# Sixteen meta tokens projected in four column groups of the array, and an earlier load of the convolution's bias

## The chip, the cores and the metric

One Trainium2 chip, eight cores. Each core runs the same program on one of the eight sequences of the batch; the cores exchange nothing. The metric is the device time in microseconds of the slowest core. On each core TensorE (PE) multiplies matrices into PSUM, ScalarE (ACT) and VectorE (DVE) move and transform data, GpSimd (POOL) makes constants and issues some of the DMAs, and SyncE (SP) issues the others. A PE product is a pair: a load of the stationary operand (the profile's PEld) and a matmul that streams the moving operand past it.

## The reference

A block with two branches for 2048 tokens of width 2048 per sequence. Sixteen learned meta tokens stand ahead of the sequence; both branches are causal, so the meta tokens act as the history of the first tokens, and their own outputs are dropped.

```
h = concatenate([meta (16 rows), x (2048 rows)])
xn = rmsnorm(h)
v, g, z_c, u, z_s, gl_c, gl_s = split(xn @ w_in)
a   = v * sigmoid(g)
y_c = silu(layernorm(causal_depthwise_conv(a, 31 taps) + dw_b)) * silu(z_c)
y_s = gelu(s5_scan(u));  y_s = y_s * sigmoid(y_s @ w_glu + b_glu) * silu(z_s)
h   = h + (sigmoid(gl_c + b) * (y_c @ w_conv) + sigmoid(gl_s + b) * (y_s @ w_ssm)) @ w_out
out = rmsnorm(h)[16:]
```

For the meta tokens only u, v and g are needed (1024 columns each): u starts the scan, v and g start the convolution's window of 31 taps.

## The kernel before

The program is written for all engines at once: a small scheduler (class Sched) notes for each operation which buffers it reads and writes, and puts semaphore waits in where another engine, or a DMA, must be done. The order on each engine is the order in which the code calls the operations; nothing is reordered later. Buffers that share a place in SBUF are tracked by their address ranges, so a write to a reused place waits for the last readers of what lay there. A few DMAs are held back to a given PE event by the code.

The stages, in order:

- Tokens are loaded in 16 tiles of 128 and the 16 meta tokens as a tile of their own (load_x, through three buffers xt), normalised (norm: ACT and DVE into xs), transposed on PE (trans) into XM (16 blocks k of 128 channels, all tokens) and XMM (the same for the meta tokens, 16 columns a block).
- u is projected with the weights wu in two halves nb of 512 columns (uproj). For a tile of tokens, 16 pairs over k accumulate a 128x512 bank. For the meta tokens the same 16 pairs have 16 stationary columns, and the bank has 16 rows; ACT copies them to UM. umeta then spreads UM over partitions by a product with selector tables SEL8, and DVE masks and sums the result (ut, utr).
- The scan over 64 groups runs on ACT, DVE and PE, with half units of gate projections (wr) between its steps on PE.
- g and v are projected with wb in two halves each (tok_unit, v_unit, with a meta unit ahead of each half): meta_unit(0) writes tanh of g to VM, meta_unit(1) multiplies v to it. ameta spreads VM by SEL16, as umeta does UM.
- The convolution is a product with banded weight tables wc that DVE builds (build_wc). The first blocks have one unit of other work between two steps (conv_block and fillg). DVE adds the bias tile dwb, the 1024 values of dw_b in all partitions, as it evicts the convolution's banks into co. The load of dwb follows ameta in the code; dwb, VM and the earlier tables lw begin at the same address, LWOFF.
- The branches' gates and output projections, and the last projection with the final norm, fill the rest on PE.

PSUM has eight banks, which the units use in turn. Names in the rows: ps is PSUM, xm and xmm are XM and XMM, wu, wb, wr are weights, um and vm are UM and VM, sel the selector tables.

Of the kernel before, what the change touches and what calls it, by code (L numbers as in the profile page):

```python
# [8 lines left out]
F32 = mybir.dt.float32  # L9
BF16 = mybir.dt.bfloat16  # L10
I32 = mybir.dt.int32
# [145 lines left out]
def build():  # L157
# [32 lines left out]
    with es:  # L190
# [65 lines left out]
        def mm(out_, lhsT, rhs, start, stop, r=(), w=(), signal=False):  # L256
            return S.op("pe", lambda e: e.matmul(out_, lhsT, rhs, start=start, stop=stop), r, w, signal=signal)  # L257

        def tr(out_, in_, idn, r=(), w=(), signal=False):
            return S.op("pe", lambda e: e.transpose(out_, in_, idn), r, w, signal=signal)  # L260

# [6 lines left out]
        def const(name, shape, dt):  # L268
            nb = esz[dt]
            for s_ in shape[1:]:  # L270
                nb *= s_
            t = T(name, shape, dt, coff[0])
            coff[0] += (nb + 31) // 32 * 32
            assert coff[0] <= XM0
            return t, t.buf()

        IDP, IDPb = const("idp", [128, 240], BF16)
        PERM, PERMb = const("perm", [128, 128], BF16)
        IOT, IOTb = const("iot", [128, NCH], F32)
        PRM, PRMb = const("prm", [128, PRW], F32)  # L280
        R8, R8b = const("r8", [128, 64], F32)
# [3 lines left out]
        MK8, MK8b = const("mk8", [128, 8], F32)  # L285
        MK8H, MK8Hb = const("mk8h", [128, 8], BF16)
        SGN, SGNb = const("sgn", [128, 1], F32)
        SEL8, SEL8b = const("sel8", [16, 2, 128], BF16)
        SEL16, SEL16b = const("sel16", [16, 128], BF16)
        UGM, UGMb = const("ugm", [128, 64, 2], BF16)  # L290
        AGM, AGMb = const("agm", [128, 128], BF16)
        BGH, BGHb = const("bgh", [128, 32], F32)
# [27 lines left out]
        XSb = [t.buf() for t in XS]  # L320
        GF = T("gf", [128, 2048], F32, D0 + 57344)
        GFb = GF.buf()
        UM = T("um", [16, 1024], BF16, D0 + 65536)
        UMb = UM.buf()
        UT = T("ut", [128, 32, 16], F32, D0 + 65536 + 2048)
        UTb = UT.buf()
        XT = [T(f"xt{i}", [128, 2048], F32, D0 + 69632 + 8192 * i) for i in range(3)]
# [90 lines left out]
        def uproj(i, nb):  # L418
            t = seq[i]
            bk = 4 + ub[0] % 4  # L420
            ub[0] += 1
            n = 16 if t == "m" else 128
            for k in range(16):
                mm(ps[bk][0:n, :], XMM.ap[:, k, :] if t == "m" else xmt(t, k), WU[nb].ap[:, k, :], k == 0, k == 15,
                   r=(XMMb if t == "m" else XMB[t], WUB[nb][k // 4]), w=(PB[bk],), signal=(k == 15))
            if t == "m":
                cp("act", UM.ap[:, nb * 512:(nb + 1) * 512], ps[bk][0:16, :], r=(PB[bk],), a=(UMb,))
                return
            act(U.ap[:, nb * 32:(nb + 1) * 32, t // 8, t % 8, :],
                ps[bk].rearrange("p (g h) -> p g h", h=16), AF.Copy,  # L430
                r=(PB[bk],), a=tuple(UB[nb * 8:nb * 8 + 8]))
# [19 lines left out]
        def consts():  # L451
            def iota(ap, pat, base, cm, b, dt_ok=True):
                S.op("pool", lambda e: e.iota(ap, pat, base=base, channel_multiplier=cm,
                                              allow_small_or_imprecise_dtypes=True), w=(b,))

            iota(IOT.ap, [[1, NCH]], 0, 0, IOTb)
            iota(JJ.ap[:, 0:8], [[-1, 8]], 7, 0, JJb)
            iota(JJ.ap[:, 8:16], [[1, 8]], 1, 0, JJb)
            S.op("pool", lambda e: e.memset(HPI.ap, PI / 2.0), w=(HPIb,))
            v = io[:, 0:128]  # L460
            iota(v, [[1, 128]], 0, -1, SMPb)
            v2 = io[:, 128:256]
# [12 lines left out]
            ts(io[:, 0:1], io[:, 0:1], 64.0, None, ALU.is_lt, r=(SMPb,), w=(SMPb,))  # L475
            ts(SGN.ap, io[:, 0:1], 2.0, -1.0, ALU.mult, ALU.add, r=(SMPb,), w=(SGNb,))
            for par in range(2):
                iota(v, [[1, 8], [0, 16]], 8 * par, -1, SMPb)
                ts(SEL8.ap[:, par, :], v[0:16, :], 0.0, None, ALU.is_equal, r=(SMPb,), a=(SEL8b,))
            iota(v, [[1, 16], [0, 8]], 0, -1, SMPb)  # L480
            ts(SEL16.ap, v[0:16, :], 0.0, None, ALU.is_equal, r=(SMPb,), w=(SEL16b,))

        def params():
            P = PRM.ap
# [462 lines left out]
        def av(nb, j):  # L947
            return A.ap[:, nb * 64:(nb + 1) * 64, j, :]

        VM = T("vm", [16, 2, 1024], BF16, LWOFF)  # L950
        VMb = VM.buf()

        def meta_unit(which, wt, wb_, nb, bk):
            for k in range(16):
                mm(ps[bk][0:16, :], XMM.ap[:, k, :], wt.ap[:, k, :], k == 0, k == 15, r=(XMMb, wb_), w=(PB[bk],),
                   signal=(k == 15))
            dst = VM.ap[:, which, nb * 512:(nb + 1) * 512]
            if which == 0:
                act(dst, ps[bk][0:16, :], AF.Tanh, scale=0.5, r=(PB[bk],), a=(VMb,))
            else:  # L960
                stt(dst, VM.ap[:, 0, nb * 512:(nb + 1) * 512], 1.0, ps[bk][0:16, :], ALU.add, ALU.mult,
                    r=(PB[bk], VMb), w=(VMb,))

        casts = [("w", 0, i) for i in range(10)] + [("o", n, h) for n in range(4) for h in range(2)]
        casts += [("w", 1, i) for i in range(10)]
# [74 lines left out]
        def ameta():  # L1040
            for nb in range(2):
                bk = 2 * nb
                mm(ps[bk], SEL16.ap, VM.ap[:, 1, nb * 512:(nb + 1) * 512], True, True, r=(SEL16b, VMb),
                   w=(PB[bk],), signal=True)
# [86 lines left out]

        load_wtc(0)
        load_wtc(1)
        meta_unit(1, WB[2], WBb[2], 0, nb8())
        for j in range(NTILE):
            v_unit(0, j, nb8())
# [40 lines left out]

        fillg(1)
        ameta()
        dma("sp", DWB.ap, dw_b.partition_broadcast(128), dsrc(), w=(DWBb,))  # L1180
        build_wc(1, 0)
        build_wc(1, 1)
        conv_tr(0, 0)
# [360 lines left out]
```

How the kernel before makes its waits and increments, by code:

```python
    def emit(self, name, e):  # L146
        for waits, fn, sig in self.eng[name]["insts"]:
            for sem, v in waits:
                e.wait_ge(sem, v)
            if fn is None:
                continue
            ins = fn(e)
            if sig is not None:
                ins.then_inc(sig[0], sig[1])
```

## Time and profile before

| | |
|---|---|
| median of three runs | 1871.41 us (1695.3 to 2025.17) |
| profiled execution | 1696.1 us |
| its span on the slowest core | 1694.5 us (cores: 1686.1 to 1694.5) |
| PE busy | 97% of the span |
| granted clock of PE, mean of the cores | 0.995 to 0.998 |
| DVE, ACT, POOL busy | 43%, 30%, 4% |

The span goes from the first to the last instruction of a core. The profiled execution is one execution of the program, and the rows below are those of its slowest core. Busy time of PE counts a matmul from its start to its modelled end, and matmuls overlap, so a full PE says that work was always in flight and not that each matmul was as short as it could be. The granted clock is a share of 2.4 GHz; a stretch between one half and one holds both levels, 1.2 and 2.4 GHz.

### The profile page before, as it was taken

How to read it: one execution, taken by the hardware profiler on the slowest of the kernel's cores; microseconds unless marked ns; L12 is line 12 of the kernel's file. 1: busy time of each engine (PE TensorE's matmuls, PEld its weight loads, DVE VectorE, ACT ScalarE, POOL GpSimd, SP SyncE). 2: the span in 40 equal slices, each digit the busy share in tenths (PEclk: the TensorE clock that was granted, in tenths of full speed). 3: DMA queues.
4: the chain of work that ended last, by engine and by line, in shares of the span. 5: the costliest groups of instructions: out<-in, count | busy, mean ns of one | idle time of the engine just before them, and what ended most of it. 6: DMA issues, size and time to landing. Idle time of an engine off the chain costs nothing.

```text
span 1694.5 us, 22937 instructions; the slowest of 8 cores (1686.1 to 1694.5 us)
## 1 busy us (share of the span) xinstructions
PE 1649.5 (97%) x8974; PEld 799.3 (47%) x8974; DVE 728.1 (43%) x1116; ACT 513.7 (30%) x739; POOL 60.5 (4%) x129
## 2 busy tenths in 40 slices
PE   5999999999999999999999999999999999999998
PEld 3544555555554444455554444444444444444443
DVE  4672788788830003375724311111111337543333
ACT  4753677777731110013321611111111000021111
POOL 1000000000000001000000000000000000000000
PEclk9999999999999999999999999999999999999999
DMA  9813122323257224992141303022221435454443
GB/s 227 227 63 50 47 67 58 81 57 78 54 113 137 50 38 55 116 113 48 27 92 31 57 13 63 1 38 38 38 38 38 139 116 182 162 184 149 149 150 124
DMA packets 33468, 148.58 MB, mean 88 GB/s; under 512 B 3969, under 2 KB 7169, under 8 KB 24193
## 3 DMA queue, kind: packets, MB, share of 16 engines
q0 software_dynamic: 13456, 58.20, 22.4%
q1 hardware_dynamic: 19906, 88.91, 15.1%
q8 instruction: 73, 1.20, 0.3%
q14 instruction: 33, 0.27, 0.1%
HBM read 178.03 MB, written 40.89 MB: 129 GB/s over the span
## 4 chain that ended last, share of the span: by engine, by line
PE 91%; ACT 4%; DMA 4%; issue 1%; DVE 1%; POOL 0%; DVEq 0%; ACTq 0%; SPq 0%; POOLq 0%
PE ps L257 89%; PE ps L260 2%; DMA wu<-wu 2%; ACT cs L229 1%; DMA dwb<-dw_b 1%; DMA xt<-x 1%; ACT L229 1%; ACT yc L229 0%; ACT wv L229 0%; ACT gst L229 0%; DVE xs L245 0%; ACT tt L229 0%; ACT xs L231 0%; DVE h L245 0%; POOL wu L263 0%
## 5 line engine op out<-in xcount | busy, mean ns | idle before, releaser
L257 PE MATMUL ps<-xm,wr 128*128 128x512 bf16 x1280 | 296.1, 379 | 1.6 <-ACT gst L229 1.6
L257 PE MATMUL ps<-wb,xm 128*128 128x512 bf16 x1024 | 226.6, 382 | 0.0
L257 PE MATMUL ps<-xm,zr 128*128 128x512 bf16 x1024 | 223.0, 379 | 0.0
L257 PE MATMUL ps<-wo,m 128*128 128x512 bf16 x1024 | 221.2, 379 | 0.0
L257 PEld LDWEIGHTS ps<-xm,wr 128*128 128x128 bf16 x1280 | 119.8, 98 | 129.5 <-issue 4.9
L257 PE MATMUL ps<-xm,gr 128*128 128x512 bf16 x768 | 169.7, 379 | 0.0
L257 PEld LDWEIGHTS ps<-wo,m 128*128 128x128 bf16 x1024 | 100.2, 98 | 120.8
L257 PEld LDWEIGHTS ps<-wb,xm 128*128 128x128 bf16 x1024 | 100.1, 99 | 120.2 <-issue 5.2
L257 PEld LDWEIGHTS ps<-xm,zr 128*128 128x128 bf16 x1024 | 99.7, 98 | 118.2
L231 ACT ACTIVATE jk<-h 128x2048 bf16<-128x2048 f32 (+1 forms) x19 | 31.2, 1641 | 324.8 <-DVE h L245 324.8
L257 PE MATMUL ps<-wu,xm 128*128 128x512 bf16 x512 | 116.8, 386 | 8.1 <-DMA wu<-wu 4.6
L257 PEld LDWEIGHTS ps<-xm,gr 128*128 128x128 bf16 x768 | 75.2, 98 | 90.6
L245 DVE SCALAR_TENSOR_TENSOR ma<-tmp,ps 128x512 f32<-128x512 bf16 x48 | 33.0, 687 | 197.0 <-PE ps L257 197.0
L229 ACT ACTIVATE tmp<-ps,bgh 128x512 bf16<-128x512 f32 x48 | 33.0, 687 | 212.3 <-PE ps L257 212.3
L229 ACT ACTIVATE tmp<-ps 128x512 bf16<-128x512 f32 x64 | 38.2, 597 | 173.2 <-PE ps L257 173.2
L245 DVE SCALAR_TENSOR_TENSOR h<-ps,x 128x512 f32<-128x512 f32 x64 | 43.6, 689 | 99.4 <-PE ps L257 82.9
L257 PEld LDWEIGHTS ps<-wu,xm 128*128 128x128 bf16 x512 | 49.7, 99 | 66.7 <-issue 12.8
L229 ACT ACTIVATE gst<-ps,bgh 128x512 bf16<-128x512 f32 x80 | 54.7, 683 | 82.4 <-PE ps L257 81.5
L257 PE MATMUL ps<-ys,mv 128*128 128x512 bf16 x320 | 69.2, 379 | 0.0
L257 PE MATMUL ps<-yc,mv 128*128 128x512 bf16 x320 | 69.2, 379 | 0.0
L245 DVE SCALAR_TENSOR_TENSOR vm<-vm,ps 16x512 bf16<-16x512 bf16 x2 | 1.4, 675 | 139.5 <-PE ps L257 139.5
L235 DVE TENSOR_TENSOR yc<-yc,tmp 128x512 bf16<-128x512 bf16 x32 | 13.6, 426 | 107.5 <-ACT tmp L229 107.5
(168 smaller groups left out, 1722.5 us busy)
## 6 DMA issues: line engine op xcount, KB each, us to landing
xt<-x SPq DMA_DIRECT2D x16, 1024.0 KB, 8.5
x<-x SPq DMA_DIRECT2D x16, 1024.0 KB, 6.9
out<-h SPq DMA_DIRECT2D x15, 1024.0 KB, 4.7
wr<-wm POOLq DMA_DIRECT2D x20, 512.0 KB, 7.8
gscr<-gst SPq DMA_DIRECT2D x20, 512.0 KB, 7.5
gr<-gscr SPq DMA_DIRECT2D x20, 512.0 KB, 3.4
wob<-wo POOLq DMA_DIRECT2D x8, 1024.0 KB, 24.1
zr<-wm POOLq DMA_DIRECT2D x16, 512.0 KB, 6.1
```

The lines of the kernel that those rows point to most:

```text
L229: return S.op("act", lambda e: e.activation(out=out_, in_=in_, func=func, bias=bias, scale=scale), r, w, a)
L231: return S.op("act", lambda e: e.activation(out=out_, in_=in_, func=func, bias=bias, scale=scale, accum_out=accum), r, w, a)
L235: return S.op(eng, lambda e: e.tensor_tensor(out=out_, in0=in0, in1=in1, op=op), r, w, a)
L245: return S.op("dve", lambda e: e.scalar_tensor_tensor(out=out_, in0=in0, scalar=scalar, in1=in1, op0=op0, op1=op1), r, w, a)
L257: return S.op("pe", lambda e: e.matmul(out_, lhsT, rhs, start=start, stop=stop), r, w, signal=signal)
L260: return S.op("pe", lambda e: e.transpose(out_, in_, idn), r, w, signal=signal)
```

## The change

Each meta unit is cut into four column groups of the array. Where a unit had 16 pairs (16 stationary columns, 512 moving columns), it has 64: for each k, the same 16 stationary columns are loaded into column group q = 0 to 3, which starts at array column 32q, and 128 of the 512 moving columns are streamed past it. Group q writes rows 32q to 32q + 15 of the bank, 128 columns wide. Each eviction becomes four, one for each group.

UM and VM have 128 partitions now, with each quarter of the columns at its own partitions and zeros elsewhere, which POOL writes once; the selector tables have 128 rows, made with one more constant (PM32, the partition number modulo 32). VM has become two tiles that lie apart, one in the place of the constant iot, one 4096 bytes behind LWOFF. The load of dwb is called before the first half of v.

```
+        def mmt(out_, lhsT, rhs, start, stop, pos, r=(), w=(), signal=False):
+            return S.op("pe", lambda e: e.matmul(out_, lhsT, rhs, start=start, stop=stop, tile_position=pos), r, w,
+                        signal=signal)
+
+        def meta_mm(w_, wbufs, bk):
+            for k in range(16):
+                for q in range(4):
+                    mmt(ps[bk][32 * q:32 * q + 16, 0:128], XMM.ap[:, k, :], w_.ap[:, k, q * 128:(q + 1) * 128],
+                        k == 0, k == 15, (0, 32 * q), r=(XMMb, wbufs(k)), w=(PB[bk],), signal=(k == 15 and q == 3))
+
+        def quarters(bk):
+            return [(slice(32 * q, 32 * q + 16), ps[bk][32 * q:32 * q + 16, 0:128]) for q in range(4)]
...
-        UM = T("um", [16, 1024], BF16, D0 + 65536)
+        UM = T("um", [128, 1024], BF16, D0 + 65536)
         UMb = UM.buf()
+        S.op("pool", lambda e: e.memset(UM.ap, 0.0), w=(UMb,))
...
+            if t == "m":
+                meta_mm(WU[nb], lambda k: WUB[nb][k // 4], bk)
+                for rows, src in quarters(bk):
+                    cp("act", UM.ap[rows, cols(nb, rows)], src, r=(PB[bk],), a=(UMb,))
+                return
...
-            iota(v, [[1, 16], [0, 8]], 0, -1, SMPb)
-            ts(SEL16.ap, v[0:16, :], 0.0, None, ALU.is_equal, r=(SMPb,), w=(SEL16b,))
+            iota(v, [[1, 16], [0, 8]], 0, 0, SMPb)
+            ts(SEL16.ap, v, PM32.ap, None, ALU.is_equal, r=(SMPb, PM32b), w=(SEL16b,))
...
-        VM = T("vm", [16, 2, 1024], BF16, LWOFF)
-        VMb = VM.buf()
+        VM = [T("vm0", [128, 512], BF16, IOTOFF), T("vm1", [128, 512], BF16, LWOFF + 4096)]
+        VMb = [t.buf() for t in VM]
+        for i in range(2):
+            S.op("pool", lambda e, i=i: e.memset(VM[i].ap, 0.0), w=(VMb[i],))
...
+            meta_mm(wt, lambda k: wb_, bk)
+            for rows, src in quarters(bk):
+                dst = VM[nb].ap[rows, cols(0, rows)]
+                if which == 0:
+                    act(dst, src, AF.Tanh, scale=0.5, r=(PB[bk],), a=(VMb[nb],))
+                else:
+                    stt(dst, dst, 1.0, src, ALU.add, ALU.mult, r=(PB[bk],), w=(VMb[nb],))
...
         load_wtc(1)
+        dma("sp", DWB.ap, dw_b.partition_broadcast(128), dsrc(), w=(DWBb,))
         meta_unit(1, WB[2], WBb[2], 0, nb8())
...
         ameta()
-        dma("sp", DWB.ap, dw_b.partition_broadcast(128), dsrc(), w=(DWBb,))
```

On PE, from the last gate unit of the scan's stage (wr) to the first transposes for the convolution (a), the order before; wb_91 and wb_92 are the halves of g, wb_93 and wb_94 those of v:

```order
L257 MATMUL ps<-xm_66,wr_49_91 128x512 x64
L257 MATMUL ps<-wb_91_133,xmm_67 16x512 x16
L257 MATMUL ps<-wb_91_133,xm_66 128x512 x256
L257 MATMUL ps<-wb_92_134,xmm_67 16x512 x16
L257 MATMUL ps<-wb_92_134,xm_66 128x512 x256
L257 MATMUL ps<-wb_93_135,xmm_67 16x512 x16
L257 MATMUL ps<-wb_93_135,xm_66 128x512 x256
L257 MATMUL ps<-wb_94_136,xmm_67 16x512 x16
L257 MATMUL ps<-wb_94_136,xm_66 128x512 x16
L257 MATMUL ps<-vm_139,sel_13_55 128x512 x2
L260 MATMUL ps<-idp_43,a_137 128x128 x16
```

And the same place of PE after, where the names count one or two further (wb_92 is the first half of g) and L260 is the line of the new helper:

```order
L257 MATMUL ps<-xm_67,wr_50_92 128x512 x64
L260 MATMUL ps<-wb_92_134,xmm_68 16x128 x64
L257 MATMUL ps<-wb_92_134,xm_67 128x512 x256
L260 MATMUL ps<-wb_93_135,xmm_68 16x128 x64
L257 MATMUL ps<-wb_93_135,xm_67 128x512 x256
L260 MATMUL ps<-wb_94_136,xmm_68 16x128 x64
L257 MATMUL ps<-wb_94_136,xm_67 128x512 x256
L260 MATMUL ps<-wb_95_137,xmm_68 16x128 x64
L257 MATMUL ps<-wb_95_137,xm_67 128x512 x16
L257 MATMUL ps<-vm_98_140,sel_13_55 128x512
L257 MATMUL ps<-vm_99_141,sel_13_55 128x512
```

No unit has moved: each meta unit stands where it stood, with 64 narrow pairs for 16 wide ones.

In SP's queue, which issues DMAs in order, the load of dwb before, behind the last stores of gates (gscr) and ahead of the first loads for the output stage (gr, mv), with its waits:

```order
L263 DMA gscr<-gst_50_92 128x2048 [waits s_act]
L263 DMA gscr<-gst_51_93 128x2048 [waits s_act]
L263 DMA dwb_154<-dw_b 128x1024 [waits s_dve,s_pe]
L263 DMA gr_123_165<-gscr 128x2048 [waits s_pe]
L263 DMA mv_141_183<-wmb 128x1024 [waits s_pe,d28]
```

And SP's queue after, at the same place:

```order
L279 DMA gscr<-gst_51_93 128x2048 [waits s_act]
L279 DMA gscr<-gst_52_94 128x2048 [waits s_act]
L279 DMA dwb_156<-dw_b 128x1024
L279 DMA gr_125_167<-gscr 128x2048 [waits s_pe]
L279 DMA mv_143_185<-wmb 128x1024 [waits s_pe,d28]
```

The load keeps its place in the queue and loses both waits, the one for DVE and the one for PE.

## Rows read from the trace of the kernel before

**Rows 1.** The page: its head, PE's busy time, the chain by engine.

```profile
span 1694.5 us, 22937 instructions; the slowest of 8 cores (1686.1 to 1694.5 us)
PE 1649.5 (97%) x8974; PEld 799.3 (47%) x8974; DVE 728.1 (43%) x1116; ACT 513.7 (30%) x739; POOL 60.5 (4%) x129
PE 91%; ACT 4%; DMA 4%; issue 1%; DVE 1%; POOL 0%; DVEq 0%; ACTq 0%; SPq 0%; POOLq 0%
```

**Rows 2.** The tile xmm: engine, operation, count, duration in ns (least, median, most).

```profile
L257 PE MATMUL ps<-wb,xmm x64: 379/379/383, 516.6 to 696.6; 128*16 128x512 bf16 x64
L257 PE MATMUL ps<-wu,xmm x32: 379/379/383, 57.2 to 113.1; 128*16 128x512 bf16 x32
```

**Rows 3.** The chain in order of time: start us, length us, what.

```profile
3.31 28.93 DMA wu<-wu
...
502.88 198.20 PE ps L257 x914
...
949.17 0.89 PE ps L260 x16
...
968.48 718.31 PE ps L257 x3328
```

**Rows 4.** Timeline 510 to 526: start, length, engine, line, operation, [idle before <-releaser].

```profile
509.63 7.07 PE L257 MATMUL ps<-xm,wr 128*128 128x512 bf16 x32
...
516.63 3.62 PE L257 MATMUL ps<-wb,xmm 128*16 128x512 bf16 x16
...
517.55 0.32 SPq L263 DMA_DIRECT2D gscr<-gst  x1
...
520.18 6.00 PE L257 MATMUL ps<-wb,xm 128*128 128x512 bf16 x27
```

**Rows 5.** Timeline of PE, 219.8 to 223.5.

```profile
220.87 0.24 PE L257 MATMUL ps<-cm,wt 128*128 128x16 bf16 x4 [0.30 <-ACT wv L229]
220.97 1.89 PE L257 MATMUL ps<-xm,wr 128*128 128x512 bf16 x8
```

**Rows 6.** Timeline around the two units with wu, 50 to 122.

```profile
61.92 1.91 ACT L231 ACTIVATE xs<-xt 128x2048 bf16<-128x2048 f32 x1 [3.54 <-DMA xt<-x]
...
64.13 0.56 ACT L250 CAST um<-ps 16x512 bf16<-16x512 f32 x1
...
67.09 1.05 PE L260 MATMUL ps<-idp,xs 128*128 128x128 bf16 x16 [1.81 <-DVE xs L245]
...
117.83 0.68 DVE L235 TENSOR_TENSOR ut<-ps,mk 128x512 f32<-128x512 f32 x1
...
119.11 3.18 PE L257 MATMUL ps<-wu,xm 128*128 128x512 bf16 x14
```

**Rows 7.** The tile dwb: its load, DVE's wait for it, time to landing.

```profile
L263 SPq DMA_DIRECT2D dwb<-dw_b x1: 333/333/333, 701.2 to 701.2; - x1
...
  DMA dwb<-dw_b: 9.3, 1
...
DMA to landing us min/median/max: 19.9/19.9/19.9
```

**Rows 8.** Timeline of PE, 700 to 728.

```profile
718.01 0.83 PE L257 MATMUL ps<-wc,ag 128*128 128x128 bf16 x12
721.96 1.44 PE L257 MATMUL ps<-wc,ag 128*128 128x128 bf16 x12 [3.12 <-DVE co L235]
723.19 4.57 PE L257 MATMUL ps<-wb,xm 128*128 128x512 bf16 x16
```

**Rows 9.** Stretches: busy time of each engine, granted clock of PE, DMA share, GB/s.

```profile
66.00:68.00 2.00, 0.91 (x17) 0.94 (x18) 1.66 (x3) 1.91 (x4) 0.00 (x0) 1.00 1.02 180
...
720.00:725.00 5.00, 3.04 (x17) 1.98 (x18) 3.88 (x3) 0.00 (x0) 0.00 (x0) 0.67 1.03 104
```

**Rows 10.** Timeline of POOL, 0 to 18.

```profile
3.82 0.14 POOL L739 MEMSET magic<- 128x1 f32 x1
3.87 0.40 POOL L453 IOTA iot<- 128x258 f32 x1
```

More of the change, by code:

```diff
@@ L257, in mm, with cols @@
             return S.op("pe", lambda e: e.matmul(out_, lhsT, rhs, start=start, stop=stop), r, w, signal=signal)
+        def mmt(out_, lhsT, rhs, start, stop, pos, r=(), w=(), signal=False):
[6 more added lines that the diff above has]
+                        k == 0, k == 15, (0, 32 * q), r=(XMMb, wbufs(k)), w=(PB[bk],), signal=(k == 15 and q == 3))
+        def cols(nb, rows):
+            return slice(nb * 512 + 4 * rows.start, nb * 512 + 4 * rows.start + 128)
+        def quarters(bk):
+            return [(slice(32 * q, 32 * q + 16), ps[bk][32 * q:32 * q + 16, 0:128]) for q in range(4)]
         def tr(out_, in_, idn, r=(), w=(), signal=False):
@@ L278, in build @@
         PERM, PERMb = const("perm", [128, 128], BF16)
+        IOTOFF = coff[0]
         IOT, IOTb = const("iot", [128, NCH], F32)
@@ L287, in build @@
         SGN, SGNb = const("sgn", [128, 1], F32)
-        SEL8, SEL8b = const("sel8", [16, 2, 128], BF16)
-        SEL16, SEL16b = const("sel16", [16, 128], BF16)
+        SEL8, SEL8b = const("sel8", [128, 2, 128], BF16)
+        SEL16, SEL16b = const("sel16", [128, 128], BF16)
+        PM32, PM32b = const("pm32", [128, 1], F32)
         UGM, UGMb = const("ugm", [128, 64, 2], BF16)
@@ L421, in uproj @@
             ub[0] += 1
-            n = 16 if t == "m" else 128
-            for k in range(16):
[L424 to L428, printed above, removed]
+            if t == "m":
[3 more added lines that the diff above has]
+                return
+            for k in range(16):
+                mm(ps[bk], xmt(t, k), WU[nb].ap[:, k, :], k == 0, k == 15,
+                   r=(XMB[t], WUB[nb][k // 4]), w=(PB[bk],), signal=(k == 15))
             act(U.ap[:, nb * 32:(nb + 1) * 32, t // 8, t % 8, :],
@@ L476, in consts @@
             ts(SGN.ap, io[:, 0:1], 2.0, -1.0, ALU.mult, ALU.add, r=(SMPb,), w=(SGNb,))
+            vi = io[:, 0:1].bitcast(I32)
+            iota(vi, [[0, 1]], 0, 1, SMPb)
+            ts(vi, vi, 31, None, ALU.bitwise_and, r=(SMPb,), w=(SMPb,))
+            cp("dve", PM32.ap, vi, r=(SMPb,), w=(PM32b,))
             for par in range(2):
-                iota(v, [[1, 8], [0, 16]], 8 * par, -1, SMPb)
-                ts(SEL8.ap[:, par, :], v[0:16, :], 0.0, None, ALU.is_equal, r=(SMPb,), a=(SEL8b,))
-            iota(v, [[1, 16], [0, 8]], 0, -1, SMPb)
-            ts(SEL16.ap, v[0:16, :], 0.0, None, ALU.is_equal, r=(SMPb,), w=(SEL16b,))
+                iota(v, [[1, 8], [0, 16]], 8 * par, 0, SMPb)
+                ts(SEL8.ap[:, par, :], v, PM32.ap, None, ALU.is_equal, r=(SMPb, PM32b), a=(SEL8b,))
+            iota(v, [[1, 16], [0, 8]], 0, 0, SMPb)
+            ts(SEL16.ap, v, PM32.ap, None, ALU.is_equal, r=(SMPb, PM32b), w=(SEL16b,))
         def params():
@@ L948, in av @@
             return A.ap[:, nb * 64:(nb + 1) * 64, j, :]
-        VM = T("vm", [16, 2, 1024], BF16, LWOFF)
-        VMb = VM.buf()
+        VM = [T("vm0", [128, 512], BF16, IOTOFF), T("vm1", [128, 512], BF16, LWOFF + 4096)]
+        VMb = [t.buf() for t in VM]
+        for i in range(2):
+            S.op("pool", lambda e, i=i: e.memset(VM[i].ap, 0.0), w=(VMb[i],))
         def meta_unit(which, wt, wb_, nb, bk):
[L954 to L962, printed above, removed]
+            meta_mm(wt, lambda k: wb_, bk)
[5 more added lines that the diff above has]
+                    stt(dst, dst, 1.0, src, ALU.add, ALU.mult, r=(PB[bk],), w=(VMb[nb],))
         casts = [("w", 0, i) for i in range(10)] + [("o", n, h) for n in range(4) for h in range(2)]
@@ L1042, in ameta @@
                 bk = 2 * nb
-                mm(ps[bk], SEL16.ap, VM.ap[:, 1, nb * 512:(nb + 1) * 512], True, True, r=(SEL16b, VMb),
+                mm(ps[bk], SEL16.ap, VM[nb].ap, True, True, r=(SEL16b, VMb[nb]),
                    w=(PB[bk],), signal=True)
```

## The prediction

> **What bounds the kernel now.** I read the page first: TensorE (PE) is busy for 97% of the span and 91% of the chain that ended last runs over it [rows 1]. PE executes in program order, so a microsecond taken out of its stream shortens the run wherever PE is itself the late one; where PE waits for something else in the same stretch, the wait grows instead. So the second reading is the chain in order of time: where it runs on PE without a break, and where it leaves PE. It is one unbroken PE piece from 968 us to nearly the end [rows 3], PE with short visits to ScalarE (ACT) before that, and it leaves PE for DMA at the start and once at 701 us, for the load of the convolution's bias. The third is the timeline around the pieces that the change touches.
>
> The profiled execution took 1696.1 us, of which 1694.5 are its span; the sum is made against 1696.1. The median shown, 1871.4, belongs to three runs between 1695.3 and 2025.2; the profile shows nothing of what the longer ones spent more, so the forecast is for an execution like the profiled one.
>
> **The meta units, price of a pair.** There are six units with the 16 meta tokens as weights, two with wu and four with wb, 96 pairs of weight load and matmul in all [rows 2]. A 512-column pair costs 718.31 / 3328 = 215.8 ns [rows 3], so 16 of them 3.45 us. Start to start the unit at 516.63 takes 3.55 us, and the 32 pairs ahead of it 7.00 instead of 6.91 [rows 4]: entering and leaving the 16-column shape costs 0.09 to 0.10 us each way. These two switches are there before and after, and cancel.
>
> After the change a unit is 64 pairs of 128 columns, four column groups in turn. No row here shows two column groups at work side by side, so their price is bounded from both sides. If the groups do not overlap, a pair costs what 128 columns cost in the plain shape: 0.89 us / 16 = 55.8 ns [rows 3], 3.57 us a unit, a loss of 0.12. If they overlap fully, each group has its 55.8 ns once in four pairs, 14 ns a pair, and something else binds: four pairs of only 16 columns take 0.10 us from the first to the work behind them, 25 ns each [rows 5]. That is the nearest row for pairs that are limited by issue and not by columns, and I take it: 64 x 25 = 1.60 us, a gain of 1.85 us for a unit.
>
> The four units with wb (gate and v) lie where the chain is PE alone, from 502.88 us for 198.20 us [rows 3], so all of that shortens the path: 4 x 1.85 = 7.4 us. The evictions become four of 128 columns. One of 512 columns took 0.56 us [rows 6], so four take 2.2 us at most, under the 3.45 us of the unit behind them, on ACT and VectorE (DVE) alike, and the banks turn round over eight. The two memsets that now stand in the queue of GpSimd (POOL) ahead of the first gate eviction are covered by the same ring: PE has seven more banks of 3.45 us before it would notice.
>
> The first unit with wu gains nothing. PE waits behind it at 67.09 for 1.81 us, for a tile that DVE normalised after ACT had waited for x to arrive at 61.92 [rows 6]. That chain does not know of the unit; the wait becomes 3.7 us. It can even cost: after a wait of 3.12 us [rows 8] the granted clock was 0.67 over the next stretch, part of it at the lower level of 1.2 GHz, while after the 1.81 us it stayed at 1.00 [rows 9]. If the clock falls here as well, the price is that of the stretch behind 721.96, worked out below: 1.56 us. I take half, 0.8.
>
> The second unit with wu gains little. DVE's first reduction of the meta rows starts at 117.83, directly behind a row of its own table work that PE does not feed, and ends at 118.5; the projection that starts at 119.11 needs that bank [rows 6]. PE can come at most 0.6 us earlier: 0.5 us.
>
> **The bias load.** DVE waited 9.3 us for it; it took 19.9 us from its issue at 701.2, since its place in SBUF held the meta rows until PE had read them [rows 7]. On PE this is a wait of 3.12 us at 721.96 [rows 8]. Behind it the clock was low: 12 pairs took 1.44 us where the same 12 had taken 0.83, and 16 pairs 4.57 where 16 take 3.62 [rows 4, 8], 0.61 and 0.95 us. After the change nothing shares the place, and in the queue of SP the load stands without a wait directly behind the last store of gates, which was issued at 517.55 [rows 4]: it goes out there, earlier than the first half of v, 190 us before its first use, ten times its 19.9 us. Gain 3.12 + 0.61 + 0.95 = 4.7 us. What is late next there? DVE has then the two bias additions, one weight table of the convolution and one v unit's product between two groups of convolution matmuls, and PE has four units of other work in each block; I see no wait that takes its place. The short wait of PE for DVE's reduction of the meta rows just behind 701 has nothing to do with the load and stays.
>
> **Small terms.** The selector matmuls use 128 rows instead of 16, which saves their two switches, 0.2 us at 700; at 117 the reduction hides it. At the start POOL clears 128x1024 of the meta rows before it issues the weight loads. A memset of one element took 0.14 us and an iota of 258 took 0.40 [rows 10], about 1 ns an element, so 0.1 to 1.2 us. The chain starts with these loads, which run until 32.24 [rows 3]; x loads fill the DMA engines meanwhile, so part of the delay is made up: I take 0.5. The added selector constants delay DVE by one more exchange with POOL ahead of the first tile; PE has to wait for weights until 32.24 anyway [rows 3], which hides it, and if that cover were gone it would cost about as much as three such small steps, under 1 us.
>
> **Sum.** 1696.1 - 7.4 - 0.5 - 4.7 - 0.2 + 0.5 + 0.8 = 1684.6 us, 0.7% less.
>
> The Trainium skill, page "TensorE: Matmul & The Clock Gate", section "Part 3: Packing small matmuls — row/col tiling", speaks against the change in one sentence: a weight load overlaps matmuls in flight only when its row group differs, and here all four groups use all rows. By that rule no load hides and the unit loses; that is the second rival. The trace bears it out badly, since plain pairs share all rows too and come every 55.8 ns.
>
> **Rivals.**
> *The groups run one after another.* For it: nothing in this trace shows them side by side. Against: nothing. Four wb units lose 0.5 us instead of gaining 7.4, the wu units lose 0.2, no wait grows at 67: 1696.1 + 0.5 + 0.2 - 4.7 - 0.2 + 0.5 = 1692.4.
>
> *Every change of group drains the array,* as the change of shape does now, at 0.095 us [rows 4], because the next group's weights may not be loaded behind the running matmul. Then a pair costs 55.8 + 95 = 151 ns and a unit 9.65 us, 6.2 more; six of them 37.2, less the 1.8 us of waiting at 67.09 that they fill: 1696.1 + 35.4 - 4.7 - 0.2 + 0.5 = 1727.1, slower. It decides from 70 ns a pair on, where the units' loss eats the bias load's gain. For it: the switches are real. Against: plain pairs change weights each time without such a gap.
>
> *The wait for the bias is replaced* by one for DVE's weight tables or their load, at 720 us: the 4.7 us are lost, 1689.3. Against: DVE had 9.3 idle us there.
>
> *The pairs come closer than 25 ns,* since groups need not share an issue slot. Then each group's own 16 x 55.8 ns bind, 0.89 us a unit, and four units gain 2.8 us more: 1681.8. The Trainium skill, page "TensorE: Matmul & The Clock Gate", same section, gives about 4 ns between the starts of tiles; no row here shows it.
>
> **How the numbers follow.** Chances: forecast 0.55, closer pairs 0.12, one after another 0.16, bias wait replaced 0.09, draining 0.08. The likeliest gives 1684.6. Low end: 1681.8 without the 0.5 and 0.8 and with both wu units coming through (3.2) is 1677.3, and two undisturbed executions of one program may differ by a few us (1695.3 and 1696.1 here): 1675. High end: 1692.4 with the start's full 1.2 us, a clock fall of 1.6 and the same spread: 1698. Left out is the draining array. A difference of 2%, 34 us, is about what a measurement of this kernel tells from no change; only a pair over 155 ns makes it slower by that, and nothing here makes it faster by that: 0.02, 0.93, 0.05.
>
> **What would show it.** The meta units: start to start of the gate unit near 517, 1.7 us if right, 3.7 or 9.7 by the rivals; pairs 25 ns apart. No wait of DVE for the bias and no PE wait near 720, and the clock there at 1.00. A longer wait of PE near 65, with a clock that falls or not behind it. PE's wait near 117 for DVE. The first weight loads about a microsecond later. The prediction is wrong if the pairs cost more than 70 ns, or if what the units give up comes back as waits between 520 and 730 us.

## The result and the profile after

The changed kernel takes 1681.88 us (median of four runs, 1680.71 to 1683.64). The ratio to the kernel before is 0.9925, 95% interval 0.9909 to 0.9941: a gain of 0.75%, nearly five times its uncertainty. Executions in which a die ran at a lower clock, such as those of 1871 and 2025 us among the four of before (median 1783.36), are left out of every ratio and every median below; the ratio here stands on 1693.94 and 1695.30 for before, 1694.6 in the mean.

The page of after, on its slowest core, 2; these lines answer to [rows 1]:

```profile
span 1682.1 us, 23373 instructions; the slowest of 8 cores (1675.6 to 1682.1 us)
PE 1625.8 (97%) x9088; PEld 796.6 (47%) x9262; DVE 729.9 (43%) x1124; ACT 515.0 (31%) x751; POOL 62.6 (4%) x133
PE 89%; ACT 4%; DVE 3%; issue 2%; DMA 1%; POOL 0%; DVEq 0%; ACTq 0%; POOLq 0%; SPq 0%
```

PE is still the bound. DMA's share of the chain fell from 4% to 1%, and DVE's rose from 1% to 3%: one kind of wait went, another came. PE shows fewer matmuls (9088) than weight loads (9262), because some matmul records are missing (before had 8974 of each, and 6 x 48 more make 9262); where a row says x15 for 16 pairs, or stands behind 0.16 to 0.22 us of "issue", that is a missing record and no wait.

The meta units now, by the tile xmm (engine, operation, count, duration in ns, first and last start, form), against [rows 2]:

```profile
L260 PE MATMUL ps<-wb,xmm x256: 219/219/223, 519.2 to 689.1; 128*16 128x128 bf16 x128
L260 PE MATMUL ps<-wu,xmm x128: 219/219/223, 55.8 to 111.8; 128*16 128x128 bf16 x128
```

The timeline of PE around the first unit with wb, on core 0, where no record is missing, against the 516.63 of [rows 4]:

```profile
511.72 4.91 PE L257 MATMUL ps<-xm,wr 128*128 128x512 bf16 x22
516.56 1.07 PE L260 MATMUL ps<-wb,xmm 128*16 128x128 bf16 x64
517.57 6.65 PE L257 MATMUL ps<-wb,xm 128*128 128x512 bf16 x30
```

From the start of the unit to the start of the work behind it are 1.01 us, where [rows 4] have 3.55. The 64 starts lie within 0.85 us: 13.5 ns a pair, and not the 25 ns of the forecast. They come in rounds of four: the pairs of a round start 3 to 4 ns apart, and the rounds follow each other at 56 ns.

The bias, by the tile dwb, against [rows 7]:

```profile
L279 SPq DMA_DIRECT2D dwb<-dw_b x1: 732/732/732, 520.5 to 520.5; - x1
its engine sat idle before it (us, times) until:
  PE ps L257: 5.2, 1
...
DMA to landing us min/median/max: 25.8/25.8/25.8
```

It goes out at 520.5, behind the last store of gates, takes 25.8 us and is there 158 us before its first use at 704.1. DVE waits for it no more, and PE's wait for co [rows 8] is gone.

The timeline of PE on core 2 behind the second unit with wu, against the rows at 117.83 and 119.11 in [rows 6]:

```profile
115.38 0.81 PE L257 MATMUL ps<-um,sel 128*128 128x512 bf16 x3
116.38 0.38 PE L257 MATMUL ps<-um,sel 128*128 128x512 bf16 x1 [0.19 <-ACT u L229]
116.60 1.05 PE L276 MATMUL ps<-idp,xs 128*128 128x128 bf16 x16
120.02 8.32 PE L257 MATMUL ps<-wu,xm 128*128 128x512 bf16 x29 [2.37 <-DVE ut L235]
...
132.06 1.06 PE L276 MATMUL ps<-idp,xs 128*128 128x128 bf16 x16
```

The stretches from 114 to 126 us on the same core, with the granted clock of PE in the third column from the end:

```profile
114.00:118.00 4.00, 3.46 (x28) 1.85 (x25) 3.58 (x6) 0.85 (x2) 0.00 (x0) 1.00 0.00 0
118.00:122.00 4.00, 1.98 (x6) 0.83 (x7) 3.52 (x6) 2.86 (x4) 0.00 (x0) 0.80 0.33 98
122.00:126.00 4.00, 3.95 (x15) 1.59 (x14) 3.35 (x7) 0.58 (x1) 0.00 (x0) 0.78 0.02 4
```

PE arrives earlier, and DVE does not: its reduction (ut) starts at 119.19, 8.3 us behind the unit's start, where before it was 8.0. PE waits 2.37 us, and behind the wait the clock is at 0.80 and 0.78, so part of each stretch is at the lower level. From the wait's end to the next transposes are 12.04 us (120.02 to 132.06), 48 pairs; before, the same 48 took 10.36 (119.11 to 129.47), PE had not stood still ahead of them, and the clock was 1.00.

Core 2 is one of four cores (0, 2, 5 and 6) on which the clock fell there; on the other four PE waited as well (2.3 to 2.4 us, on core 7 1.6), and the clock stayed. Further on in the stage PE waits for ACT (wv), 2.42 us in both kernels. This is core 0, first before and then after:

```profile
151.92 3.61 PE L257 MATMUL ps<-wu,xm 128*128 128x512 bf16 x16 [2.42 <-ACT wv L229]
...
154.72 5.30 PE L257 MATMUL ps<-wu,xm 128*128 128x512 bf16 x16 [2.42 <-ACT wv L229]
```

Behind this wait the clock fell on three cores before and on all eight after, at 1.7 us each.

The timeline of PE at the first unit with wu, on the same core, against 67.09 in [rows 6]:

```profile
55.84 1.07 PE L260 MATMUL ps<-wu,xmm 128*16 128x128 bf16 x64
61.13 1.86 PE L276 MATMUL ps<-idp,xs 128*128 128x128 bf16 x16 [4.21 <-DVE xs L245]
```

The unit is short, and the wait behind it long: 4.21 us for the next tile of tokens, then transposes at half speed (1.86 for 1.05). And the start of POOL's timeline, against [rows 10]:

```profile
1.06 0.95 POOL L343 MEMSET um<- 128x1024 bf16 x1 [0.36 <-POOLq L158]
...
2.24 2.26 POOL L279 DMA_DIRECT2D wu<-wu  x4
```

The clearing of UM takes 0.95 us ahead of the weight loads.

One wait is there before and after, for DVE's reduction of the meta rows of the convolution (amt). After, on core 2:

```profile
692.76 0.59 PE L257 MATMUL ps<-vm,sel 128*128 128x512 bf16 x2
693.19 0.61 PE L276 MATMUL ps<-idp,a 128*128 128x128 bf16 x8
696.12 0.61 PE L276 MATMUL ps<-idp,a 128*128 128x128 bf16 x8 [2.32 <-DVE amt L235]
696.56 5.30 PE L257 MATMUL ps<-wb,xm 128*128 128x512 bf16 x16
```

The last row is 16 wide pairs, 3.62 us at full clock. That wait was 2.11 us before.

To see the whole, I took on each core the times between the first starts of six groups of PE: the first and second meta unit with wu (U1, U2), the first gate unit of the scan's stage (wr, 344.2 to 344.3 us in all kernels from there to the first unit with wb), the first unit with wb (W), the first transposes of a, the first convolution product (wc) and the first transposes behind the convolution (co). Means of the eight cores in us, from the profiled execution of each kernel:

| kernel | start to U1 | U1 to U2 | U2 to wr | W to a | a to wc | wc to co | last end |
|---|---|---|---|---|---|---|---|
| before | 57.0 | 51.6 | 61.4 | 184.4 | 7.5 | 238.4 | 1690.2 |
| after | 55.8 | 52.7 | 63.1 | 174.0 | 8.3 | 234.9 | 1678.5 |
| one group | 55.8 | 52.5 | 61.2 | 184.7 | 8.4 | 234.9 | 1687.4 |
| group after group | 56.0 | 52.2 | 61.7 | 182.1 | 7.7 | 234.9 | 1684.3 |
| half the columns | 56.4 | 52.5 | 63.4 | 172.4 | 7.0 | 234.9 | 1676.4 |
| bias alone | 56.2 | 51.7 | 61.7 | 184.4 | 7.7 | 234.9 | 1686.3 |
| bias held | 55.8 | 52.1 | 62.5 | 174.0 | 8.5 | 238.9 | 1681.7 |
| reduction later | 56.3 | 52.9 | 59.9 | 174.0 | 8.1 | 234.9 | 1675.9 |
| other bank | 56.1 | 51.7 | 60.0 | 174.0 | 4.4 | 234.9 | 1670.9 |
| other bank, again | 55.7 | 53.0 | 59.7 | 174.0 | 4.4 | 234.9 | 1671.5 |
| first unit wide | 56.0 | 52.6 | 59.3 | 174.0 | 4.4 | 234.9 | 1670.9 |
| clearing behind | 56.3 | 51.8 | 59.0 | 174.0 | 4.4 | 234.9 | 1670.1 |
| both wu units wide | 56.1 | 52.3 | 62.2 | 174.0 | 4.4 | 234.9 | 1673.7 |

In the first two columns the cores of one kernel lie 1.3 to 5.0 us apart, in W to a less than 0.1. U2 to wr scatters as well, since the clock behind the wait for wv falls on some cores and not on others (between two and all eight): five kernels with the same code in this stage, from "reduction later" to "clearing behind", have 59.0 to 60.0.

The experiments test two theories. The first: four column groups work at the same time, each at the pace of its own columns, and this gives the four units with wb some 10 us, the bias some 4.4, while the units with wu lose. The rival: the pair's price is one of issue, or the gain is the bias load's and the shorter evictions', and the groups have little to do with it.

### The profile page after: what moved, and what is told of

It is laid out like the page before. It is cut to its first block, busy times and chain, and to the rows that moved or that the text cites. A ratio compares the mean times of both kernels' runs of the same rounds, so it can differ in the third digit from the quotient of the medians.

```text
span 1682.1 us, 23373 instructions; the slowest of 8 cores (1675.6 to 1682.1 us)
## 1 busy us (share of the span) xinstructions
PE 1625.8 (97%) x9088; PEld 796.6 (47%) x9262; DVE 729.9 (43%) x1124; ACT 515.0 (31%) x751; POOL 62.6 (4%) x133
## 4 chain that ended last, share of the span: by engine, by line
PE 89%; ACT 4%; DVE 3%; issue 2%; DMA 1%; POOL 0%; DVEq 0%; ACTq 0%; POOLq 0%; SPq 0%
PE ps L257 87%; PE ps L276 2%; ACT cs L229 1%; DVE xs L245 1%; DMA xt<-x 1%; ACT xs L231 1%; ACT L229 1%; ACT yc L229 0%; DVE pt L235 0%; ACT wv L229 0%; ACT gst L229 0%; ACT tt L229 0%; PE ps L260 0%; DVE h L245 0%; DVE smp L235 0%
## 5 line engine op out<-in xcount | busy, mean ns | idle before, releaser
L257 PE MATMUL ps<-xm,wr 128*128 128x512 bf16 x1236 | 289.2, 379 | 3.7 <-ACT gst L229 1.6
L257 PE MATMUL ps<-wb,xm 128*128 128x512 bf16 x998 | 222.6, 381 | 1.8 <-issue 0.6
```

## Experiments on the price of a pair

**One group.** All 64 narrow pairs of a unit go into column group 0, the four quarters one after another, and one eviction of 512 columns follows:

```
-            for k in range(16):
-                for q in range(4):
-                    mmt(ps[bk][32 * q:32 * q + 16, 0:128], ..., (0, 32 * q), ...)
+            for q in range(4):
+                for k in range(16):
+                    mmt(ps[bk][0:16, q * 128:(q + 1) * 128], ..., (0, 0), ...)
```

> The changed kernel with all 64 pairs of a meta unit in column group 0, the four quarters of the columns one after another and one eviction of 512 columns. Theory (the gain is that four groups run side by side): pairs 55.8 ns apart, unit 3.6 us; the four wb units lose 4 x 2.7 = 10.8 us, the wait behind the second wu unit goes, 1682 + 10.8 - 1.6 = about 1691 us. Rival (narrow pairs are cheap by themselves, at an issue limit of 25 ns or less): unit 1.6 us or less, 1682 to 1685.

Measured: 1691.28 us (median of eight executions), ratio 0.9977 (0.9967 to 0.9988). PE's timeline at the first unit with wb:

```profile
514.91 3.74 PE L260 MATMUL ps<-wb,xmm 128*16 128x128 bf16 x64
518.58 1.69 PE L257 MATMUL ps<-wb,xm 128*128 128x512 bf16 x7
```

The unit is 3.67 us from start to start, 0.12 more than in [rows 4], and its 64 starts are 55.8 ns apart, as in the plain 128-column pairs of [rows 3]. The same number of pairs, loads and columns costs 3.6 times as much in one group as in four, so it is the groups side by side that give the time, and the four evictions instead of one give nothing that shows. What is left of the gain, 0.23%, is as large as that of the bias alone (0.24%, below): this is where the rival "one after another" stood, at 1692.4.

**Group after group.** Four groups as in the change, but all sixteen k of a group ahead of the next group:

```
-            for k in range(16):
-                for q in range(4):
+            for q in range(4):
+                for k in range(16):
```

> The changed kernel with the same 64 pairs in the same four column groups, but group by group: 16 pairs of group 0, then 16 of group 1, and so on. Theory (matmuls start in program order, and two neighbours overlap only when their groups differ): pairs 55.8 ns apart within a group, unit 3.5 us, as with one group. Rival (PE looks ahead and lets later groups start): unit 0.85 us, nothing changes.

Measured: one execution, 1687.62 us. The 64 starts of a unit take 2.88 us, 45.7 ns a pair. Neither 13.5 nor 55.8: the expected 3.5 us, without any overlap, was off by 0.64 us a unit. PE's timeline on core 2:

```profile
573.42 3.10 PE L260 MATMUL ps<-wb,xmm 128*16 128x128 bf16 x64
```

Inside the unit the records show where the 0.64 us come from. These are the starts of consecutive matmuls on core 2 around the first change of group, in us:

```
515.595 515.651 515.707 515.713 515.763 515.772 515.819 515.828 515.875 515.884 515.940 515.995
```

Two ladders with rungs of 56 ns stand in each other there (.707 .763 .819 .875 and .713 .772 .828 .884 .940). At each of the three changes some four pairs of one group run beside four of the next, 0.21 us saved. So the order of the instructions decides: here groups overlapped only where their pairs stood close together in the stream.

**Half the columns.** Each pair of the changed kernel streams 64 columns and not 128, so that half of the meta tokens' columns are left out; the evictions take 64 columns with them:

```
-                    mmt(ps[bk][32 * q:32 * q + 16, 0:128], XMM.ap[:, k, :], w_.ap[:, k, q * 128:(q + 1) * 128],
+                    mmt(ps[bk][32 * q:32 * q + 16, 0:64], XMM.ap[:, k, :], w_.ap[:, k, q * 128:q * 128 + 64],
```

> The changed kernel with 64 instead of 128 moving columns in each pair of a meta unit; the other half of the meta tokens' u, g and v is left out and stays zero. It asks what sets the 13.5 ns between pairs. Theory 1 (the columns of a group: 128 of them come every 55.8 ns, a quarter is 14.0): plain pairs of 64 columns come every 29 ns, so 7.2 ns a pair, unit 0.46 us. Theory 2 (an issue limit of its own at 13.5 ns): unit stays at 0.85 us. In between: the limit lies between 7 and 13.5 ns.

Measured: one execution, 1680.51 us. PE's timeline on core 1:

```profile
573.66 0.68 PE L260 MATMUL ps<-wb,xmm 128*16 128x64 bf16 x64
574.27 4.06 PE L257 MATMUL ps<-wb,xm 128*128 128x512 bf16 x18
```

From start to start 0.61 us, the starts within 0.48: 7.6 ns a pair. With half the columns the price falls from 13.5 to 7.6 ns, so with 128 columns it is the columns that set it and not issue. The rounds of four, 56 ns apart there, are 29 ns apart here in the first nine rounds. From about the tenth the starts no longer come in fours but evenly, every 8.2 to 8.3 ns, 33 ns a round: near 8 ns a pair something else begins to bind, and no run shows what.

## Experiments on the bias

**Bias alone.** The kernel before, with VM in two tiles away from the place of dwb (16 partitions, wide pairs), and the lines that use VM changed to fit; the load's call stays behind ameta:

```
-        VM = T("vm", [16, 2, 1024], BF16, LWOFF)
+        VM = [T("vm0", [16, 512], BF16, IOTOFF), T("vm1", [16, 512], BF16, LWOFF + 4096)]
```

> The kernel before, with the meta rows of g and v in two tiles away from the place of the bias, and nothing else changed: wide units, and the call of the load where it was. Theory (the place in SBUF held the load back, not its place in the code): the load goes out behind the last store of gates near 517, DVE and PE do not wait for it, and the gain is 0.8 to 4.6 us by core: 1694.5 - 1 to 4.6, about 1691 us. Rival 1 (the call's place decides): load at 701, 1694.5. Rival 2 (whole 9.3 us): 1685.

Measured: 1690.62 us (median of nine executions), ratio 0.9976 (0.9966 to 0.9985), 4.4 us less than the 1695.04 of before in this comparison (sixteen executions). The tile dwb:

```profile
L263 SPq DMA_DIRECT2D dwb<-dw_b x1: 550/550/550, 517.7 to 517.7; - x1
...
DMA to landing us min/median/max: 25.5/25.5/25.5
```

The load goes out at 517.7 although its call stands where it stood. So freeing the place in SBUF is enough, and with the place free the earlier call adds nothing. What the earlier call would do with the place still shared was not run.

**Bias held.** The changed kernel, with the load behind ameta again and held until PE has read the meta rows:

```
-        dma("sp", DWB.ap, dw_b.partition_broadcast(128), dsrc(), w=(DWBb,))
...
         ameta()
+        dma("sp", DWB.ap, dw_b.partition_broadcast(128), dsrc(), w=(DWBb,),
+            after=((S.eng["pe"]["src"], S.eng["pe"]["src"].count),))
```

> The changed kernel, with the load of the bias held back until PE has done the selector matmuls of the meta rows, as it was before; the column groups stay. Theory (the load is worth what PE waited for it and ran slowly behind it, 0.8 us on some cores to 4.6 on others): 1682 + 1 to 4.6, about 1685 us, DVE waits for the load again and PE near 712. Rival 1 (the column groups gave the whole gain): 1682. Rival 2 (the whole 9.3 us that DVE waited come back): 1691.

Measured: 1686.30 us, ratio 0.9950 (0.9937 to 0.9962), 4.4 us over the changed kernel. The tile dwb on core 2, with what DVE waited for:

```profile
  DMA dwb<-dw_b: 7.5, 1
...
DMA to landing us min/median/max: 18.3/18.3/18.3
```

The timeline of PE, first on core 2 and then on core 0:

```profile
711.84 0.83 PE L257 MATMUL ps<-wc,ag 128*128 128x128 bf16 x12 [1.38 <-DVE co L235]
712.51 3.62 PE L257 MATMUL ps<-wb,xm 128*128 128x512 bf16 x16
715.96 0.61 PE L276 MATMUL ps<-idp,a 128*128 128x128 bf16 x8
...
709.42 1.17 PE L257 MATMUL ps<-wc,ag 128*128 128x128 bf16 x12 [2.82 <-DVE co L235]
710.80 4.57 PE L257 MATMUL ps<-wb,xm 128*128 128x512 bf16 x15 [0.22 <-issue]
715.21 0.61 PE L276 MATMUL ps<-idp,a 128*128 128x128 bf16 x8
```

The old wait is back with both of its parts. On core 2 it was 1.38 us and nothing slowed behind it; on core 0 it was 2.82 us, and from its end to the next transposes the same work took 5.79 us and not 4.12. All other cores waited 2.1 to 3.2 us and slowed behind it. The slowest core of this execution (1684.54 us, the second shortest of six) is core 2, which was spared the second part.

## Experiments on the units with wu, and a better version

**Reduction later.** The changed kernel, with umeta called one unit of tokens later:

```
-                if i == 7:
+                if i == 8:
```

> The changed kernel, with the spreading of the meta rows of u (four selector matmuls and DVE's reductions) one unit of u later, so that PE does not need DVE's first reduction at once. Theory (the second narrow wu unit made PE wait 2.4 us for DVE, and the clock that fell behind the wait cost 1.7 more): both go, 1682 - 4.1 = 1678 us, time from the second wu unit to the first gate unit of the scan's stage 59.0 us instead of 63.1. Rival 1 (DVE is the bound there, the wait moves): 1682. Rival 2 (the clock falls for another reason): 1679.6, the wait gone and the low clock still there.

Measured: 1678.72 us (median of four executions), ratio 0.9904 (0.9888 to 0.9920). PE's timeline on core 3:

```profile
124.21 0.38 PE L257 MATMUL ps<-um,sel 128*128 128x512 bf16 x1 [0.19 <-ACT u L229]
124.91 3.40 PE L257 MATMUL ps<-wu,xm 128*128 128x512 bf16 x15 [0.33 <-DVE ut L235]
```

The stretches there, the granted clock third from the end:

```profile
118.00:122.00 4.00, 4.00 (x20) 1.85 (x19) 3.79 (x5) 2.27 (x4) 0.00 (x0) 1.00 0.34 100
122.00:126.00 4.00, 3.48 (x17) 1.32 (x16) 3.51 (x9) 0.60 (x1) 1.99 (x4) 1.00 0.00 0
```

With a unit of work between, the wait is 0.33 us, the clock stays at 1.00 on all eight cores, and the stage is 3.2 us shorter than in the changed kernel. It is 59.9 us and not the 59.0 expected, since behind the later wait for wv the clock still fell on six cores; on the two others the stage takes 58.6 us, where before it took 60.8 on the cores without a fall.

**Other bank.** That kernel, with ameta's second product in bank 3 and not in bank 2:

```
-                bk = 2 * nb
+                bk = 3 * nb
```

> The kernel with the spreading of u one unit later, and the selector matmuls of g and v in PSUM banks 0 and 3 instead of 0 and 2, so that the next transposes on PE do not need a bank that DVE still reduces. Theory (PE waits 2.3 us for that bank and then runs 16 pairs in 5.3 us instead of 3.6, clock low behind the wait): both go, 1679.4 - 4.0 = 1675.4 us. Rival 1 (the wait moves to the weight tables or the copy of the meta rows): 1679. Rival 2 (the wait goes, the clock falls anyway): 1677.

Measured: 1674.94 us (median of three executions), ratio 0.9879 (0.9860 to 0.9899). PE's timeline on core 0:

```profile
688.10 0.59 PE L257 MATMUL ps<-vm,sel 128*128 128x512 bf16 x2
688.53 1.06 PE L276 MATMUL ps<-idp,a 128*128 128x128 bf16 x16
689.42 3.62 PE L257 MATMUL ps<-wb,xm 128*128 128x512 bf16 x16
```

The second eight transposes went into the bank that DVE was still reading; with another bank all sixteen run through. The wait of 2.32 us and the slow pairs behind it are gone, 3.7 to 3.9 us on the way from a to wc on the mean (2.5 on a core without slow pairs, 4.2 on one with them). This beats both kernels. A second series of the same kernel, as the common base of the last two below:

> The kernel with the reduction of the meta rows one unit later and with the second bank, again, as the common base of the two next to it. Both theories: 1675 us, ratio 0.988.

The two of its executions that are not left out took 1673.77 and 1674.96 us.

**First unit wide.** That kernel, with the first unit with wu as before, 16 wide pairs:

```
+            if t == "m" and nb == 0:
+                for k in range(16):
+                    mm(ps[bk][0:16, :], XMM.ap[:, k, :], WU[nb].ap[:, k, :], k == 0, k == 15, ...)
+                cp("act", UM.ap[0:16, 0:512], ps[bk][0:16, :], r=(PB[bk],), a=(UMb,))
+                return
```

> The kernel of the other bank, with the first wu unit as it was before: 16 pairs of 512 columns. Theory (what this unit gives up is lost in PE's wait for x right behind it): the same time within 1 us of the kernel of the other bank, PE waiting some 2.5 us less near 60. Rival (the gain passes through): 2.5 us slower.

Measured: 1674.65 us, ratio 0.9879 (0.9860 to 0.9898). The same time. Between the two units PE stands still for 1.65 us on the mean of the cores, and for 3.34 and 3.85 in the two series with the narrow unit: of the 2.5 us that the narrow unit saves, 1.7 to 2.2 are seen to come back as waits for DVE's next tiles of x (xs, rst, xm), spread over the stage and not all near 60, and the rest is within the scatter.

**Both wu units wide.** The same for both halves:

```
+            if t == "m":
+                for k in range(16):
+                    mm(ps[bk][0:16, :], XMM.ap[:, k, :], WU[nb].ap[:, k, :], k == 0, k == 15, ...)
...
```

> That kernel with both units with wu as before, 16 wide pairs each (the four with wb stay in four groups). Theory that the second unit's 2.5 us come through once the reduction stands a unit later: 1677.3. Theory that the stretch behind it is set by DVE and not by PE, so that a wide unit costs nothing there: 1675.

Measured: 1676.63 us (1675.94 to 1677.32). U2 to wr is 62.2 us and not 59.0 to 60.0; on the cores without a fall behind the wait for wv it is 61.2 and not 58.6. So the second unit's 2.5 us come through once the reduction stands later, about 2 of them in the time; in the place that the change left it, the stage lost 1.7.

**Clearing behind.** The clearing of UM is moved behind the weight loads and four constants in POOL's queue:

```
-        S.op("pool", lambda e: e.memset(UM.ap, 0.0), w=(UMb,))
...
             iota(v, [[1, 128]], 0, -1, SMPb)
+            S.op("pool", lambda e: e.memset(UM.ap, 0.0), w=(UMb,))
```

> That kernel with the clearing of the 128x1024 meta rows taken from ahead of the weight loads in the queue of POOL to behind four constants, where POOL waits for DVE. Theory that the clearing delays the start by its 0.95 us: the first weight load is issued 0.95 us earlier, the first unit of meta tokens starts about 1 us earlier and the time is 1674.0. Theory that the arrival of the x tiles sets the start: the load is issued earlier as well, but the first unit and the time stay, 1675 within 0.5.

Measured: 1674.27 us (1674.06 to 1674.73). POOL's timeline:

```profile
1.60 2.26 POOL L279 DMA_DIRECT2D wu<-wu  x4 [0.19 <-issue]
4.81 0.96 POOL L481 MEMSET um<- 128x1024 bf16 x1
```

The loads go out 0.64 us earlier, and the first unit starts at 56.3 us on the mean of the cores, where the kernels with the clearing ahead have 55.7 to 56.4. The start is set by something else, so the clearing costs nothing that shows there, and the time lies between the two executions of the base in the same series. (The ratios of this series to before have wide intervals, 0.9703 to 0.9962 here and 0.9746 to 0.9946 for both units wide, since one execution of before took 1718.9 us; so its kernels are compared with each other.)

## Why the prediction was right and wrong

The time was 1684.6 forecast and 1681.9 measured, a gain of 11.5 us forecast and 12.7 measured: the sum started from the profiled 1696.1, and the executions that the ratio stands on took 1694.6. That the two gains lie so close is luck: the largest terms were wrong with opposite signs, by 2.8 and 2.2 us. In us, measured as differences of the stages' means, with the selector's own 0.2 us taken out of the units with wb:

| term | forecast | measured |
|---|---|---|
| four units with wb | -7.4 | -10.2 |
| second unit with wu | -0.5 | +1.7 |
| bias | -4.7 | -3.5 mean; -4.4 in both experiments' medians |
| selector, and the wait behind it | -0.2 | +0.6 |
| start and first unit with wu | +0.5 +0.8 | -0.1 |

The measured means add up to -11.5; the slowest core, which the metric takes, gained 12.7, and 0.9 of the difference of 1.2 lies in the bias.

**The price of a pair was mis-sized.** The mechanism was right, the value was not: "That is the nearest row for pairs that are limited by issue and not by columns, and I take it: 64 x 25 = 1.60 us". The 25 ns of those four pairs of 16 columns in one shape [rows 5] are no limit for pairs in different groups: with 64 columns in four groups they came every 7.6 ns. The lower bound that stood beside it, each group's own 55.8 ns once in four pairs, is what was measured: rounds of four at 56 ns, 1.01 us for a unit from start to start and not 1.7. This was the rival "closer pairs", at 0.12, and its gain for a unit (2.56) is within 0.02 of the measured 2.54. Its 1681.8 agrees with the measured 1681.9 only because the other errors and the base cancel: it is a gain of 14.3 us, where 12.7 were measured. The rival of draining, 151 ns a pair, was out by a factor of ten, and that of one after another is what happens in one group.

The Trainium skill, page "TensorE: Matmul & The Clock Gate", section "Part 3: Packing small matmuls — row/col tiling", has a number and a rule here. Its 4 ns between the starts of tiles is what the records show inside a round: on core 0 the first four matmuls of the unit start at 516.563, .567, .570 and .573, the next round begins 59 ns later, and the later ones follow at 56. Its rule that a weight load overlaps running matmuls only when the row group differs, taken alone, does not hold for column groups here: all four share all rows, and 64 loads and matmuls took 0.85 us where one group took 3.52.

**The second unit with wu was a wrong step.** "PE can come at most 0.6 us earlier: 0.5 us" counted the gain that was left and not what the wait would cost. The prediction priced a fall of the clock behind the first unit, where PE had waited already, and put it at nothing behind the second, where the change made a new wait of 2.4 us out of none. On the mean the unit gave 2.5 us, the new wait took 2.3, the clock behind it 0.8 (1.7 us on four of eight cores), and the clock behind the older wait for wv 1.1 (it fell on five cores more). The stage lost 1.7 us; with the reduction a unit later it gains 1.5 on before. Whether the new wait causes the falls behind the older one is open: in the three kernels with the long wait for ut (after, half the columns, bias held) the clock fell behind wv on all 24 cores, in the ten others on 42 of 80.

**The bias was right.** Wait and slow pairs both returned when the load was held, both went when its place was freed. On the slowest core of each kernel wc to co fell from 239.7 to 234.9 us, the 4.7 of the sum and 0.1. On the mean it is 3.5, since the price differs by core: PE's wait for co before was 1.2 to 4.4 us, and the clock fell behind it on four of eight. The metric takes the slowest core. Nothing took the wait's place, as the text had it.

**The selector's 0.2 us went into the next wait.** The two switches are saved, and DVE's reduction ends no earlier: PE's wait for it grew from 2.11 to 2.32 us. "The short wait of PE ... stays" was right on the wait and blind to what it can cost: behind it seven cores ran slowly, four before. That it was seven is mostly chance, since behind the same 2.32 us the clock fell on one core with half the columns, on four with group after group, on six with the reduction later and on all eight with one group and with the bias held. So of the +0.6 only the 0.2 of the wait, against the 0.2 saved, belongs to the change for certain.

**The start and the first unit cost nothing that shows.** The forecast had +1.3; start to U2 changed by -0.1 on the mean, and it is 107.9 to 108.6 us in the four kernels with a wide first unit and 107.8 to 109.2 in the seven with four groups interleaved. The clock did fall behind the longer wait, on three of eight cores, but the next tile's x is late anyway. "First unit wide" and "clearing behind" show no difference either, within a scatter of about half a microsecond in the time.

**What a measurement can tell was wrong by a factor of ten.** "A difference of 2%, 34 us, is about what a measurement of this kernel tells from no change" rested on three executions between 1695.3 and 2025.2 us. The sixteen of before behind the ratios of the bias experiments lie between 1692.75 and 1696.07, within 0.2%, and 12.7 us are clear of that. The prediction's own 11.5 us were a visible gain, and it gave "no change" 0.93. The range in us held the time.

## What to carry to other kernels

A matmul with few stationary columns can be cut into column groups, interleaved pair by pair. With 128 columns a pair, the price of a unit was then one group's own stream, and the bound that followed from the columns was a better guess than a row from another shape. Before counting the gain, look at who is waited for behind the unit: time that PE gives up ahead of a slow engine came back as a wait here, and a wait of some 2 us can cost 1.7 us more in the clock, so move the waiting step later as well. A buffer or a bank that shares a place with a late reader can hold a load or a product back, wherever its call stands in the code; look for such places first, since a place in SBUF and a bank of PSUM were worth about 4 us each here (4.4 and 3.8).

## What the runs showed of the hardware

The clock behind one and the same wait differs by core. In the kernel before, PE waited 2.11 us for amt on all cores; these are core 0 and core 7:

```profile
699.16 0.61 PE L260 MATMUL ps<-idp,a 128*128 128x128 bf16 x8 [2.11 <-DVE amt L235]
699.61 3.62 PE L257 MATMUL ps<-wb,xm 128*128 128x512 bf16 x16
...
703.73 0.61 PE L260 MATMUL ps<-idp,a 128*128 128x128 bf16 x8 [2.11 <-DVE amt L235]
704.17 5.30 PE L257 MATMUL ps<-wb,xm 128*128 128x512 bf16 x16
```

The same work in front, the same wait, and then 3.62 us at a granted clock of 1.00 from 699 to 703 (2.4 GHz), or 5.30 at 0.58 from 704 to 708 (part of it at 1.2 GHz). With 2.32 us, in the changed kernel, seven of eight cores fell, and in other kernels with this wait between one and eight. Behind the 2.42 us for wv five and seven cores fell in the two series of one and the same program. What decides it for one core is open, so a difference of a few falls between two profiled executions says little by itself.

Matmuls of different column groups seem to start out of step with the order of the program: in "group after group" the records have two ladders of 56 ns in each other at each change of group. The records do not name the group, so that is read from the rungs alone, since pairs of one group were never closer than 55 ns.
